# The last RG-LRU block's square root and scan moved into the first GLA head, and one lot of diagonal matmuls, in a hybrid FoX / RG-LRU / GLA layer on eight cores

### Which function is being tuned?

```
xn = rms_norm(x); z = xn @ w_in          # q,k,v,forget | LRU input, gate | GLA q,k,v,rank-16 gate,output gate | 3 merge gates
A  = forgetting attention, 8 heads x 128 # score + c_t - c_s, c = cumsum(log f)
B  = gelu(lg) * rg_lru(causal_conv(lx))  # 8 blocks: a = exp(8 r log_sigmoid(lam)); h = a h + sqrt(1 - a^2) i x
C  = rms_norm(gla(q, k, v, gates)) * silu(og)   # 4 heads, chunks of 64, state 128 x 256
mix = (sum_b sigmoid(mg_b) * (y_b @ w_branch[b])) @ w_out
x = x + rms_norm(mix)
x = x + rms_norm(relu(rms_norm(x) @ w_up)^2 @ w_down)
```

### What does the change do?

ACT now casts the two units of head 0's values ahead of the last LRU block's `gates_chain`, no longer behind it; the last block's root moves from the front of head 0 to behind the head's first two value tiles (L1111), and the copies of the turned queries and gate rows (L1064, L1066) move behind the head's log-sigmoid. On DVE both low halves of the values' units stand together, the last `lru_input` comes behind them, and the head's `KG` directly behind that, ahead of `lru_out(0)`; `gelu_first(1)` and the last `lru_scan` move from the front of head 0 to behind the sums of its gates and behind its states. At the up-projection PE makes both calls of `add_scaled` ahead of the first unit (before, the second stood between the first and the second unit), and ACT and DVE do the four `sum_high` and `sum_low` in a row, with a cast and a low half behind them that stood in their middle.

```diff
@@ PE, up-projection
-                    if j == 0 and i < 2:
-                        add_scaled(i)
+                    if j == 0 and i == 0:
+                        add_scaled(0)
+                        add_scaled(1)
                     if j == 0:
                         pe.wait_ge(x2t_sb, i + 1)
@@ ACT
             scaled_out(GQN, ("gq",), gqn_sb)
+            hi_after(("gq", 3))
             gates_chain(LRU_N - 1)
-            hi_after(("gq", 3))
             hi_after(("gk", 0))
-            lru_root(LRU_N - 1)
-            act.wait_ge(trgq_pe, 1)
             for parity in range(2):
                 act.wait_ge(k_stored[parity], 8 * FOX_H)
-            act.activation(GQT, turned(zb("trgq")), ACT.Copy, scale=DH_SCALE).then_inc(gqt_sb, 1)
-            act.wait_ge(trlg_pe, 2)
-            act.copy(LGT[:, 4:8, :], turned(zb("trlg", 1))).then_inc(lgt_sb, 1)
...
                 act.activation(EA, EA, ACT.Ln, bias=1.0).then_inc(gln, 1)
+                if h == 0:
+                    act.wait_ge(trgq_pe, 1)
+                    act.activation(GQT, turned(zb("trgq")), ACT.Copy, scale=DH_SCALE).then_inc(gqt_sb, 1)
+                    act.wait_ge(trlg_pe, 2)
+                    act.copy(LGT[:, 4:8, :], turned(zb("trlg", 1))).then_inc(lgt_sb, 1)
...
                 ins.then_inc(gvn_sb, 1)
+                if h == 0:
+                    lru_root(LRU_N - 1)
                 hi_after(("gv", h, 1))
...
-            sum_high(0)
-            sum_high(1)
+            for i in range(4):
+                sum_high(i)
             hi_after(OUT[7])
-            sum_high(2)
-            sum_high(3)
             hi_after(("up", 0, 0))
@@ DVE
             lru_scan(LRU_N - 2)
-            lo_after(("gq", 2))
-            lru_input(LRU_N - 1)
             lo_after(("gq", 3))
-            lru_out(0)
...
             dve.memset(KTT[:, 0:PLAIN], 0.0)
+            lru_input(LRU_N - 1)
+            wait_units(dve, ("gk", 0), 0)
+            normed(KG, H[0]).then_inc(kg_sb, 1)
+            lru_out(0)
             for h in range(GLA_H):
                 fill = GLA_FILL[h]
-                if h == 0:
-                    wait_units(dve, ("gk", h), 0)
-                    normed(KG, H[0]).then_inc(kg_sb, 1)
-                    gelu_first(1)
-                    lru_scan(LRU_N - 1)
...
-                if h > 0:
+                if h == 0:
+                    gelu_first(1)
+                else:
                     wait_units(dve, ("gk", h), 0)
                     normed(KG, H[0]).then_inc(kg_sb, 1)
...
                 lo_after(fill[2][-1])
                 if h == 0:
+                    lru_scan(LRU_N - 1)
                     lru_out(1)
...
-            sum_low(0)
-            sum_low(1)
+            for i in range(4):
+                sum_low(i)
             lo_after(OUT[5])
-            sum_low(2)
-            sum_low(3)
```

### Where does the old version spend its time?

How to read it: one execution, slowest core, us unless ns; L and a number is a source line. 1 busy time by engine, 2 the same in 40 slices (tenths; PEclk the granted TensorE clock), 3 DMA queues, 4 the chain that set the end, 5 groups by cost and what they waited for, 6 DMA issues and landing times. The chain is left out here.

```text
span 522.6 us, 7158 instructions; the slowest of 8 cores (518.5 to 522.6 us)
## 1 busy us (share of the span) xinstructions
PE 502.5 (96%) x2678; PEld 386.2 (74%) x2678; DVE 399.3 (76%) x574; ACT 343.7 (66%) x484; POOL 54.1 (10%) x86
## 2 busy tenths in 40 slices
PE   5999999999999999999979999999999989999995
PEld 4676878688868886887569788797886666666663
DVE  4768997968696789676967975747567969999893
ACT  5898383765276637662998665845557769888771
POOL 2622100120012001100000100000000002231000
PEclk9999999999999999999989999999999989999999
DMA  8999897454644554157842874527259999999950
GB/s 231 334 307 343 268 293 239 129 133 143 194 132 137 143 186 133 56 156 220 241 157 64 247 233 135 191 80 201 82 168 305 317 344 342 308 332 347 335 180 25
DMA packets 30934, 109.88 MB, mean 210 GB/s; under 512 B 3856, under 2 KB 4208, under 8 KB 30644
## 3 DMA queue, kind: packets, MB, share of 16 engines
q1 hardware_dynamic: 27972, 99.66, 60.6%
q0 software_dynamic: 2928, 9.77, 6.8%
HBM read 107.03 MB, written 2.39 MB: 209 GB/s over the span
## 5 line engine op out<-in xcount | busy, mean ns | idle before, releaser
L1226 DVE TENSOR_TENSOR w_lo<-w_raw,w_hi 128x1024 fp32r<-128x1024 f32 x152 | 188.1, 1270 | 33.1 <-ACT w_hi L866 29.2
L866 ACT CAST w_hi<-w_raw 128x1024 fp32r<-128x1024 f32 x147 | 150.5, 1050 | 75.4 <-PE psum L532 43.3
L532 PE MATMUL psum<-xn_hi_lo,w_hi 128*128 128x512 f32 x320 | 102.5, 402 | 1.2 <-DVE w_lo L1226 1.2
L542 PE MATMUL psum<-w_hi,xn_hi_lo 128*128 128x256 f32 x512 | 96.1, 289 | 4.3 <-DVE arena_a L1235 3.5
L542 PEld LDWEIGHTS psum<-w_hi,xn_hi_lo 128*128 128x128 f32 x512 | 81.3, 194 | 6.9 <-DVE arena_a L1235 4.9
L542 PE MATMUL psum<-w_lo,xn_hi_lo 128*128 128x256 f32 x256 | 73.1, 286 | 0.0
L532 PEld LDWEIGHTS psum<-xn_hi_lo,w_hi 128*128 128x128 f32 x320 | 61.1, 192 | 16.1 <-issue 2.8
L518 PE MATMUL psum<-w_hi,xn_hi_lo 128*80 128x512 f32 x208 | 68.1, 409 | 0.0
L532 PE MATMUL psum<-xn_hi_lo,w_lo 128*128 128x512 f32 x160 | 63.4, 396 | 0.0
L518 PE MATMUL psum<-w_hi,mix_x_hi_lo 128*80 128x512 f32 x160 | 51.2, 401 | 2.0 <-DVE w_lo L1226 0.9
L542 PEld LDWEIGHTS psum<-w_lo,xn_hi_lo 128*128 128x128 f32 x256 | 49.8, 195 | 0.0
(11 more groups left out here) (275 smaller groups left out, 716.8 us busy)
## 6 DMA issues: line engine op xcount, KB each, us to landing
w_raw<-in_wu SPq DMA_DIRECT2D x152, 512.0 KB, 8.0
w_raw_tail<-in_wu SPq DMA_DIRECT2D x32, 512.0 KB, 16.0
arena_a<-in_ck POOLq DMA_DIRECT2D x4, 512.0 KB, 7.3
arena_a<-in_vp POOLq DMA_DIRECT2D x4, 512.0 KB, 10.8
arena_b<-in_xt SPq DMA_DIRECT2D x4, 432.0 KB, 8.8
lru_w<-in_wax POOLq DMA_DIRECT2D x8, 128.0 KB, 4.2
arena_a<-in_s POOLq DMA_DIRECT2D x1, 1024.0 KB, 8.5
out_gs_new<-arena_a POOLq DMA_DIRECT2D x1, 1024.0 KB, 11.1
```

What stands on the lines that cost most here:

```text
L532: mm = pe.matmul(bank, w_[w][:, k, :], XHL[:, k, x, :], start=(i == 0), stop=(i == len(passes) - 1))
L542: mm = pe.matmul(H2[:, t * 2 * P:(t + 1) * 2 * P], XHL[:, k, x, t * P:(t + 1) * P], w(u + k // 4)[:, (k % 4) * 256:(k % 4 + 1) * 256], sta ...
L866: act.copy(high(u), raw_of(u)).then_inc(w_hi, 1)
L1226: dve.tensor_tensor(low(u), raw_of(u), high(u).bitcast(F32), ALU.subtract).then_inc(w_lo, 1)
```

### How long did it take before?

| | before |
|---|---|
| median of 3 runs | 527.2 us (527.08 to 527.46) |
| the profiled execution | 524.66 us |
| its span on the slowest core (first to last instruction) | 522.6 us, core 7 |
| spans of the 8 cores | 518.5 (core 1) to 522.6 us |
| PE busy | 502.5 us (96%) |
| DVE, ACT, POOL busy | 399.3 (76%), 343.7 (66%), 54.1 us (10%) |
| HBM read | 107.03 MB, 209 GB/s over the span |

### Faster or slower?

Faster: a run takes 0.83% less time than it did.

Beside each other on one chip the changed kernel took 524.07 us (median of 22 runs) and the kernel before 528.02 us (22 runs); the ratio is **0.9917, with an interval of 0.9896 to 0.9939**. Against the 528.02 us that is 4.4 us less. A later comparison, told among the experiments, gives 0.994. (The runs reach up to 579.63 us, because in some the cores of one die ran at a lower clock throughout; the ratios leave these out.) The profiled execution took 526.98 us, one of the longest that the ratio counts (520.29 to 527.0), so I compare stages first and spans afterwards.

What follows compares the result with a forecast made beforehand. PE was taken to bound the kernel, busy 502.5 of 522.6 us on core 7, the slowest. Head 0's 3.05 us and the up-projection's 1.9 made 5.0 off the 527.2 median: 522.2 us, 8-in-10 range 520.0 to 525.7.

Steps and rivals of the forecast that it cites:

- The keys' wait goes: Head 0's values: PE's wait of 2.65 us for `KG` goes, and 1.7 us of half clock behind it on six cores.
- The third segment's wait: Head 0's third segment: a new wait of 0.8 us, because the table load and root delay the states; bounds 0 to 1.5.
- Head 1's wait: Head 1's values: a new wait of 0.5 us for `KG`, because DVE has no idle time; between 0 and 1.5.
- The price of the root's switch: ACT in head 0: table load 1.28 us and root 0.63 us, 1.9 together, without the skill page's drain of 1.38.
- I take the fall, -1.9 us: Up-projection: the clock still falls to half, as on four cores of eight before, so 1.9 us are gained.
- the case that it didn't: Up-projection at full clock: PE waits 0.7 us for the low half of (up, 0, 3), and 2.9 us are gained.
- Core 7 still sets the time: Whole span: core 7 goes from 522.6 to 517.6 us and stays slowest, core 1 reaching 516.2.
- the first rival: Head 0's third segment, perhaps the up-projection: new waits cost clock, 1.7 us a stretch, giving 523.9 or 525.6; chance 0.2.
- granted clock below 1.00 behind 285 on the slowest core: Profile after, behind 285 us: one of the signs listed as showing the prediction wrong.
- the weights did come earlier: From about 380 us on: rival that full transfer engines keep weights from coming earlier, 1.9 us lost, 524.1; chance 0.06.
- The gain did arrive in head 0: Head 0: rival that ACT or DVE lags cancel the gain, leaving only the up-projection's, 525.3; chance 0.08.
- nothing made the kernel slower: New waits and up-projection: rival of further half-clock stretches at 1.7 us each, 529.0 with four; chance 0.05.

Runs made afterwards that it cites:

- second comparison: The changed kernel unaltered, run again beside the kernel before on another chip: 523.05 us against 525.54 us, ratio 0.9940 (0.9912 to 0.9968).
- e2: The kernel before with only the up-projection's half of the change, head 0 as before: 524.37 us, ratio 0.9977 (0.9946 to 1.0008).
- e3: The changed kernel with head 0's `KG` moved behind `lru_out(0)` again, so the keys come a little late: 523.0 us (1 run).
- e5: The changed kernel with the last `lru_scan` and `lru_out(1)` moved into head 1, the root left ahead of head 0's casts: 519.66 us (1 run).
- e1: The changed kernel with the up-projection as it was, so only head 0's half: 525.3 us, ratio 0.9981 (0.9951 to 1.0011) against the kernel before.
- e4: The changed kernel with the last root four casts later on ACT: 520.11 us, ratio 0.9899 (0.9861 to 0.9937) against the kernel before.
- e7: e4 with a second unit between state matmuls and segments in heads 2 and 3: 518.73 us, ratio 0.9884 (0.9848 to 0.9920) against the kernel before.

### Why was the prediction right, and which step failed?

The forecast was 5.0 us less; the ratio gives 4.4, and 3.2 in the second comparison. That it came out so near is partly luck: core 7's span, on which the sum was made, fell by 7.1 us, and another core set the time.

- **The keys' wait goes: shown.** `KG` was to be done at 267.65, with 0.1 to 0.2 us to spare. These rows are DVE's, core 7:

```profile
267.05 0.68 DVE L1236 TENSOR_TENSOR arena_a<-psum,rnorm 128x512 f32<-128x512 f32 x1
...
287.40 0.42 DVE L1576 COPY arena_a<-psum 128x256 f32<-128x256 f32 x1
...
289.41 0.48 DVE L1567 SCALAR_TENSOR_TENSOR arena_a<-arena_a,cols 128x256 f32<-128x256 f32 x1
...
302.93 0.68 DVE L1236 TENSOR_TENSOR arena_a<-psum,rnorm 128x512 f32<-128x512 f32 x1
```

  It was done at 267.73, and PE came at 267.91. Behind these values no core has half clock any more.
- **The third segment's wait: right, 0.62 us for 0.8.** The states start at 287.40 (said: 287.25) and L1567 ends at 289.89 (289.75); PE came to the segment at 289.33, 0.3 later than the 289.0 that I had worked out. Head 0's stage shrank by 3.57 us on core 7, where the prediction's terms up to there give 2.65 + 1.7 - 0.8 = 3.55. On cores 0 and 1, which had kept the clock, it shrank by 2.47 and 2.43 us, where 2.65 - 0.8 gives 1.85: in the kernel before PE waited there another 0.19 and 0.18 us for the decayed keys (L760, for DVE's L1547), a wait that the slower clock covers on the other six. So between cores the fall was worth 1.0 to 1.1 us, not 1.7.
- **Head 1's wait: 0.28 us for 0.5,** again because PE came later (303.39 for 302.9), while `KG` was done at 303.61 (303.4). The stage behind is 0.6 to 0.7 us longer at full clock. Most of it is at this place: on core 1 the first value matmul starts 9.40 us behind head 1's logits for 8.85 before, which is 0.28 of idle time, 0.16 because it no longer overlaps the matmul ahead of it, and 0.11 in the fill before. So in time the term of 0.5 was right.
- **The price of the root's switch is the row's.** ACT's rows in head 0, core 7:

```profile
278.92 0.87 ACT L1112 ACTIVATE arena_a<-psum,rnorm_tok 128x256 f32<-128x256 f32 x2
279.81 1.28 ACT L973 ACT_TABLE_LOAD   x1
281.11 0.63 ACT L973 ACTIVATE arena_b<-arena_b 128x512 f32<-128x512 f32 x1
```

  The load starts 0.02 us after the tiles and the root 0.02 us after the load. The Trainium skill (ScalarE: Activation LUTs, "What ACT_TABLE_LOAD costs") adds a drain of 1.38 us to a load of about this length; the trace doesn't show one here, and the wait of 0.62 us has no room for it. The measurement decides.
- **The failed step is the up-projection's clock: "I take the fall, -1.9 us".** The clock fell on no core, neither in the changed kernel's two profiles nor in e2, e3 and e5; core 7 gained 2.82 us, next to the 2.9 that I had written for the case that it didn't, and the wait of 0.7 that belongs to that case is there with 0.58. My reason was that the turns and short matmuls which stood in front of the fall all stay. What goes is the 0.80 us of idle time between them and the first unit, and with it nearly all falls: 6 of 16 core stages with the old order (before, e1), 3 of 56 with the new one. The three, in e4 and e7, come with no idle time between the fill ahead of the turns and the first unit, and cost 0.4 to 0.5 us; the wait of 0.58 us for the low half three units on is not there on these cores. So the short matmuls, which the prediction blamed, can be followed by a fall without any idle time, but seldom are.
- **"Core 7 still sets the time" failed too.** It was the slowest core of one profile by three stretches at half clock, and no core sets the time for good: in 38 runs of the kernel before each of the eight is the slowest at least once, core 7 in 7, and in 29 of the changed kernel core 7 in none. A sum on the slowest core of one profile counts what befell that core. In the profile after, the slowest is core 5, 6.7 us later than in the profile before in what precedes the change, and with half clock in heads 2 and 3. In the second profile it is core 6, whose time from L636 on is as short as any of the eight, 261.2 us, but which started L636 at 258.84. In the second comparison the mean core's span fell by 3.6 us and the slowest core's by 3.0. This is why 7.3 us on core 7 are 3 to 4 us of time.
- **The rivals.** The new wait in head 0 cost no clock on any of 40 cores (changed twice, e1, e3, e5), against the first rival. The "wrong" sign "granted clock below 1.00 behind 285 on the slowest core" is there all the same, on core 5 twice, but in heads 2 and 3, behind waits of 0.64 us that the kernel before has too. Casts wait for no transfer from 424 us on, on cores 5 and 7: the weights did come earlier. The gain did arrive in head 0, and nothing made the kernel slower.

Open is what delays the early weights on some cores. The code there is that of the kernel before, of which I have one profile, without such a delay; in e2, which has that code too, core 1 started L636 at 257.84, and in e5, whose code there is the same again, no core started it later than 254.88. I did not test it.

### What carries over to other kernels?

Before moving a piece of work off a critical wait, replay the queues row by row up to the next place where the waiting engine needs something: here the two new waits came out to within 0.2 us, and the remedy, the root four casts later, could have been read from the same replay. Where the clock falls behind a wait, ask for the idle time and for the work on both sides of it, and take the fall away with the wait. When several cores run, compare them by stages, because the slowest core may owe its place to something far from the edit.

### What did the runs show of the hardware?

I had not expected that a wait's place would matter as much as its length for TensorE's clock. Idle for 2.6 to 2.7 us ahead of the values: the lower level, 1.2 GHz, behind it on 13 of 16 cores (before, e2). Idle for 1.0 to 1.1 us at the same place: on none of 8 (e3). Idle for 0.8 us between short matmuls and the up-projection's first unit: on 6 of 16. Idle for 0.64 us among the short matmuls of the segments: in 34 of 128 cases. Idle for 0.60 us ahead of the state matmuls: in none of 16 (e7). The Trainium skill (TensorE: Matmul & The Clock Gate, "A second HAM failure mode: psum-queue depth-cycling") tells of a kernel whose short idle times between groups of matmuls make the clock swing between its two levels; heads 2 and 3 agree with it, with 0.64 us of idle time. What separates these cases from the segments of head 0, where 0.62 us cost no clock on 40 cores with two units between the state matmuls and the segments, e7 suggests but does not settle.
